# Matrix-memory gates: input and forget gates of a layer in one round of products over 36 weight columns

## What was changed

The gate weights get a tile of their own, `gate_w`, with 36 columns for each layer and feature tile: the input gate in columns 0 to 3, zeros in 4 to 31, the forget gate in columns 32 to 35. VectorE fills it once, for both layers, ahead of `lam_start` in the first feed-forward stage: one memset and two copies. A layer then has 8 gate products with 36 weight columns each, where it had 16 with 4 columns. They leave the input gate on partitions 0 to 3 and the forget gate on partitions 32 to 35 of the same 256 bank columns, and the bias additions read the second gate from there.

```diff
+        gate_w = sb("gate_w", [PARTS, 2 * KT, 32 + HEADS])
...
+        gate_w_ready = sem("gate_w_ready")
...
-                wif = P("w_if", l * KT * 2 * HEADS, KT * 2 * HEADS).rearrange("p (k c) -> p k c", k=KT)
-                for s in range(2):
-                    for k in range(KT):
-                        last = mm(bank[4][0:HEADS, s * TOK:(s + 1) * TOK], wif[:, k, s * HEADS:(s + 1) * HEADS], H[:, k, :],
-                                  start=k == 0, stop=k == KT - 1)
+                pe.wait_ge(gate_w_ready, 1)
+                for k in range(KT):
+                    last = mm(bank[4][0:32 + HEADS, 0:TOK], gate_w[:, l * KT + k, :], H[:, k, :], start=k == 0, stop=k == KT - 1)
                 last.then_inc(gates_done, 1)
...
+            def gates_apart():
+
+                did(v.memset(gate_w[:, :, :], 0.0))
+                both_gates = P("w_if", 0, 2 * KT * 2 * HEADS).rearrange("p (k c) -> p k c", k=2 * KT)
+                v.tensor_copy(gate_w[:, :, 0:HEADS], both_gates[:, :, 0:HEADS])
+                v.tensor_copy(gate_w[:, :, 32:32 + HEADS], both_gates[:, :, HEADS:2 * HEADS]).then_inc(gate_w_ready, 1)
+
             def lam_start():
+                gates_apart()
                 lam = P("lam", 0, 2 * KT)
                 v.scalar_tensor_tensor(lamt[:, 0, :], lam, -1.0, lam, ALU.mult, ALU.max).then_inc(abs_ready, 1)
...
                 for s in range(2):
-                    did(v.tensor_scalar(row(3 + s), bank[4][0:HEADS, s * TOK:(s + 1) * TOK],
+                    did(v.tensor_scalar(row(3 + s), bank[4][32 * s:32 * s + HEADS, 0:TOK],
                                         P("b_if", 2 * l + s)[0:HEADS, :], None, ALU.add))
```

## The program it belongs to

```python
for l in range(DEPTH):                       # DEPTH = 2
    h = rms_norm_2(x, norm_mix_g[l])         # 256 tokens x 1024
    z = h @ w_in[l]
    a_x, a_y, m_u, m_o, m_i, m_f, xa_q, gate_pre = split_columns(z)
    ...
    y_ml = mlstm_branch(m_u, m_o, m_i, m_f, ...)
...
def mlstm_branch(u, o_pre, i_pre, f_pre, ...):
    ...
    ig = i_pre.astype(jnp.float32) + b_i.astype(jnp.float32)   # 256 x 4
    fg = f_pre.astype(jnp.float32) + b_f.astype(jnp.float32)   # 256 x 4
    h = mlstm_chunkwise(q, k, v, ig, fg)
```

## Where the time went without the edit

| | |
|---|---|
| median of three runs | 3351.86 us (3351.82 to 3354.64) |
| the profiled execution's own time | 3351.75 us |
| its span | 3349.9 us, 52214 instructions |
| PE (TensorE matmul) busy | 3240.5 us, 97% |
| PEld (weight load, overlaps PE) | 2917.6 us, 87% |
| DVE (VectorE) | 1999.6 us, 60% |
| ACT (ScalarE) | 1652.3 us, 49% |
| POOL (GpSimd) | 1291.4 us, 39% |
| chain that ended last, by engine | PE 86%; DVE 5%; issue 4%; POOL 3%; ACT 2% |
| weight loads of line 991 (4 columns), min/median/max | 82/87/131 ns, 64 records |
| weight loads of line 722 (128 columns, fp32), mean | 190 ns, 1088 records |

### Profiler output for the unedited kernel

How to read it: one execution, slowest core, us unless ns; L and a number is a source line. 1 busy time by engine, 2 the same in 40 slices (tenths; PEclk the granted TensorE clock), 3 DMA queues, 4 the chain that set the end, 5 groups by cost and what they waited for, 6 DMA issues and landing times.

```text
span 3349.9 us, 52214 instructions
## 1 busy us (share of the span) xinstructions
PE 3240.5 (97%) x20284; PEld 2917.6 (87%) x20284; DVE 1999.6 (60%) x2041; ACT 1652.3 (49%) x1958; POOL 1291.4 (39%) x523
## 2 busy tenths in 40 slices
PE   7999999999799999999999999999999999999998
PEld 7998999998569989888999999897888888888886
DVE  4544644644434466171544472445998998998997
ACT  4333334332124335540433455413777777777775
POOL 6764687881018855340688773230000000000000
PEclk9999999999789999999999999999999999999999
DMA  5443454543225433344445443245988988988995
GB/s 220 168 151 139 165 186 152 187 176 138 76 76 183 181 139 139 126 151 141 174 177 187 154 160 140 108 157 199 372 337 341 372 338 338 372 339 339 371 340 202
DMA packets 96649, 704.23 MB, mean 210 GB/s; under 512 B 10736, under 2 KB 10736, under 8 KB 10896
## 3 DMA queue, kind: packets, MB, share of 16 engines
q1 hardware_dynamic: 96336, 701.31, 56.3%
q10 hardware_dynamic: 144, 1.05, 0.1%
q0 software_dynamic: 48, 0.13, 0.0%
HBM read 701.40 MB, written 1.05 MB: 210 GB/s over the span
## 4 chain that ended last, share of the span: by engine, by line
PE 86%; DVE 5%; issue 4%; POOL 3%; ACT 2%; DMA 0%; DVEq 0%; POOLq 0%; ACTq 0%
PE bank L611 21%; PE bank L612 21%; PE bank L613 21%; PE bank L722 8%; POOL half_lo L573 3%; DVE kept L2216 2%; PE bank L1013 2%; PE bank L719 1%; PE bank L1153 1%; PE bank L816 1%; PE bank L687 1%; PE bank L838 1%; PE bank L1199 1%; PE bank L1171 1%; PE bank L736 1%
## 5 line engine op out<-in xcount | busy, mean ns | idle before, releaser
L573 POOL TENSOR_TENSOR half_lo<-ring,half_hi 128x1024 fp32r<-128x1024 f32 x518 | 1290.5, 2498 | 917.6 <-ACT half_hi L1283 913.5
L1283 ACT ACTIVATE half_hi<-ring 128x1024 fp32r<-128x1024 f32 x518 | 544.6, 1057 | 763.1 <-PE bank L613 666.0
L611 PE MATMUL bank<-h_hi,half_hi 128*128 128x256 f32 x2928 | 839.2, 287 | 16.1 <-POOL half_lo L573 8.4
L612 PE MATMUL bank<-h_lo,half_hi 128*128 128x256 f32 x2928 | 831.0, 284 | 0.0
L613 PE MATMUL bank<-h_hi,half_lo 128*128 128x256 f32 x2928 | 830.8, 284 | 0.0
L611 PEld LDWEIGHTS bank<-h_hi,half_hi 128*128 128x128 f32 x2928 | 564.4, 193 | 23.5 <-issue 6.6
L612 PEld LDWEIGHTS bank<-h_lo,half_hi 128*128 128x128 f32 x2928 | 564.5, 193 | 0.7
L613 PEld LDWEIGHTS bank<-h_hi,half_lo 128*128 128x128 f32 x2928 | 564.4, 193 | 0.0
L1691 ACT ACTIVATE expert_parts<-ring 128x1024 fp32r<-128x1024 f32 x336 | 337.2, 1055 | 113.3 <-PE bank L613 113.3
L1691 ACT ACTIVATE expert_parts<-kept 128x1024 fp32r<-128x1024 f32 x336 | 337.1, 1054 | 83.8 <-PE bank L613 82.1
L611 PE MATMUL bank<-expert_parts,h_hi 128*128 128x512 f32 x896 | 359.3, 401 | 3.5 <-DVE expert_parts L2363 2.0
(11 more groups left out here) (332 smaller groups left out, 5004.0 us busy)
## 6 DMA issues: line engine op xcount, KB each, us to landing
ring<-stream SPq DMA_DIRECT2D x327, 1024.0 KB, 4.8
kept<-experts SPq DMA_DIRECT2D x168, 1024.0 KB, 7.0
ring<-experts SPq DMA_DIRECT2D x168, 1024.0 KB, 6.6
con<-consts SPq DMA_DIRECT2D x1, 1505.0 KB, 8.5
kept<-x_in SPq DMA_DIRECT2D x1, 1024.0 KB, 5.0
kept<-mem SPq DMA_DIRECT2D x1, 1024.0 KB, 16.5
lent<-mem SPq DMA_DIRECT2D x1, 1024.0 KB, 18.5
lent<-mem ACTq DMA_DIRECT2D x1, 1024.0 KB, 8.0
```

The lines of the kernel that those rows point to most:

```text
L573: nc.gpsimd.tensor_tensor(half_lo[:, h % HALVES, :], ring[:, u % RING, s * HALF:(s + 1) * HALF], half_hi[:, h % HALVES, :].bitcast(F32), A ...
L611: mm(dst, w_hi, x_hi, start=start, stop=False, skip_group_check=shared)
L612: mm(dst, w_hi, x_lo, start=False, stop=False, skip_group_check=shared)
L1283: nc.scalar.activation(half_hi[:, h % HALVES, :], ring[:, u % RING, s * HALF:(s + 1) * HALF], ACT.Copy).then_inc(hi_ready, 1)
```

## Measured

The edit hardly moved the run time (-0.19%).

The changed kernel took 3347.8 us (median of 20 runs, 3344.61 to 3350.18). Beside it the kernel before took 3353.76 us (20 runs, 3351.5 to 3357.02). The ratio is 0.9981, 95% interval 0.9975 to 0.9987, which is 0.19% or about 6.4 us faster.

What follows compares the result with a forecast made beforehand. TensorE was taken to bound the kernel where the change acts. Gains of 3.5 us in each layer, 7.0 us together, with nothing added for the padding, gave 3345.0 us, 8 in 10 between 3341.5 and 3349.0.

Steps and rivals of the forecast that it cites:

- 16 records fewer in each layer, 0.219 us each, 7.0 us in all: Gate products of both layers: 16 of 32 matmul records go at 0.219 us, 3.5 us a layer, 7.0 us together.
- 36 columns are loaded behind the matmuls as 4 are: Gate weight loads: even a 128-column load of 190 ns is below 219 ns, so 36 columns should hide too.
- In the first layer the slow records stay, and full-clock records go: First layer's gate stretch, granted clock 0.81: slow records come first and stay; 16 full-clock records go, 3.5 us.
- Nothing gives the gain back: Behind the gates: TensorE goes straight on, and VectorE's convolution moves forward by the same amount, so the gain stays.
- The padding fits into VectorE's idle time: At about 98 us: memset and two copies, 7 us at worst, within 8 us of VectorE idle time; nothing on the path.
- The rival of 3355 us: First stage: three operations of 2.4 us delay GpSimd and TensorE, convolution loses both layers' gain; 3355 us, no own chance given.

## Afterwards

### Why the prediction was right

The main cause of the gain is that TensorE makes 8 gate products a layer where it made 16. Each product leaves two records of 0.219 us at full clock. The two gate stretches, both on the chain that ended last (the waits and work that decide when the kernel ends), fell from 8.55 to 5.26 us and from 7.00 to 3.57 us, 6.72 us together. The kernel before with only the input gate's 8 products in each layer, 4 columns wide and without padding, measured the same ratio as the whole change (0.9981), and 16 products of 36 columns with the padding measured no gain (1.0004). Making the 16 narrow products twice cost 13.91 us in the two stretches, 0.217 us a record.

- **16 records fewer in each layer, 0.219 us each, 7.0 us in all.** Held: 6.72 us in the two profiles, 6.9 to 7.4 us between runs of equal mean granted clock (made at different times), 6.4 us by the ratio of all runs. That is 0.19% where 0.21% were forecast, so it fell just within 0.2%, which had a chance of 0.46, and not over it, which had 0.50.
- **36 columns are loaded behind the matmuls as 4 are.** Held. A load of 36 columns took 113 ns and one of 4 took 87, both below the 219 ns between matmul records; 32 wide records took 7.03 us and 32 narrow ones 7.00. The Trainium skill, page "TensorE: Matmul & The Clock Gate", section "LDWEIGHTS (loading the stationary operand)", says that a load costs its columns divided by 1.2, in ns. By that rule 32 more columns are an estimated 27 ns, and the trace agrees with 26. For a whole load the trace does not agree: the rule makes 30 ns of 36 columns and 3 ns of 4, where 113 and 87 ns were measured, and the measured ones count.
- **In the first layer the slow records stay, and full-clock records go.** Held nearly: 3.29 us went where 3.5 were forecast. Before, the granted clock was 0.50 from 1206.3 to 1209.2 us and 1.00 from 1209.5 us on; after, it was 0.50 from 1208.5 to 1211.6 us and 1.00 from 1211.9 us on. So the slow part stayed, and it was a little longer. The 16 records that are left there took 5.26 us, and 3.57 us in the second layer at clock 1.00.
- **Nothing gives the gain back.** Held. The time from the first gate stretch's end to the second's start was 689.35 us and is 689.41, and from there to the end 1438.69 and 1438.74. ScalarE's read of the first `mu` unit, behind which the convolution on VectorE starts, came 5.98 us after the end of the gate stretch both before and after (1220.84 - 1214.86 and 1219.76 - 1213.78). With the gate products made twice, 7 us more in each layer, the two times were 689.38 and 1438.67 us, so nothing is absorbed in that direction either.
- **The padding fits into VectorE's idle time.** Held for TensorE, but the step counted loosely. The bound was three operations of 2.35 us against two idle stretches of 2.76 and 5.23 us, yet only the first of them lies ahead of VectorE's next job. The new instructions took 4.6 us and still fitted ahead of it, because the small operation behind them fell from 2.35 to 0.16 us: together 4.76 us, where that operation and the idle time had been 5.11 us. The idle time shrank to 0.30 us; in the kernel with the padding alone it was gone, and 4.65 us of idle time ahead of the job after were left. TensorE paid nothing: it was busy for all 10.00 us from 100 to 110 us before, after and with the padding alone, and that last kernel took 3352.27 us beside 3354.53, ratio 0.9996. The changed kernel's first gate product did start 2.21 us later than before (1208.52 against 1206.31 us), but the kernel with 8 narrow products and no padding started it later still (1209.12 us), and in both the 128 fp32 records at 960 us had run slower, at a granted clock of 0.83 where it had been 1.00.
- **The rival of 3355 us**, in which small operations push the first stage back and the convolution takes the gain, showed nowhere: the padding alone did not push the first stage back, and the times behind each gate stretch stayed as they were.
- **The time, 3345.0 us against 3347.8.** The range held. 1.9 of the 2.8 us come from the base: the sum started at 3351.86 us, a median of three runs, and over 20 runs the kernel before has 3353.76. Between the two medians of 20 runs the change gained 5.96 us, where the forecast, rounded, had taken off 6.86. Of these 0.9 us, 0.14 are the two stretches, which gave 6.72 us; the rest fits the mix of granted clocks in the runs, but this is not shown, as the clock of those runs of the kernel before is not on record. Of the changed kernel's 20 runs, 4 had the highest mean clock, 8 the middle one and 8 the lowest, and their medians are 3344.98, 3347.29 and 3349.40 us. Whether the change itself moves this mix is not settled by so few runs.

### What to carry to other kernels

Where TensorE is on the chain throughout, products with few weight columns cost as much as wide ones. With 256 tokens as the moving operand, one record cost 7.00 / 32 = 0.219 us with 4 weight columns, 7.03 / 32 = 0.220 us with 36, and 27.91 / 128 = 0.218 us with the 128 of the products at 960 us, all at a granted clock of 1.00. So two small sets of weights on the same moving operand can share one round if their outputs may lie on different partitions. Here the second set was put at column 32; no run tries another place. Filling a padded tile once on an engine that has waits anyway cost nothing on the chain here. The safe room for it is the idle time ahead of that engine's next job. Idle time behind that job helps only if the job may come late; with the padding alone the first idle stretch was used up, and TensorE still lost nothing. With a gain of a few microseconds in three milliseconds, compare runs of equal mean granted clock and the stretches of the two traces, not two single spans: here the spans differ by 4.4 us, where equal clocks say 6.9 to 7.4.

### What the runs showed of the hardware beyond that

- The same 128 plain fp32 records took 27.91 us in one execution and 30.89 us in another, with granted clock 1.00 and 0.83 in the 20 us around their start. Just ahead of them, from 950 to 960 us, TensorE was busy 6.70 us of 10 in the first and 6.87 in the second, and from 930 to 940 us the granted clock was 0.50 in both; why it fell again in one of them only is not shown. Among six profiled executions the three with a mean granted clock of 0.984 had the fast stretch, and the three with 0.983 or 0.982 the slow one. The runs of the kernel before group the same way: medians of 3352.11, 3354.16 and 3356.78 us for a mean clock of 0.984, 0.983 and 0.982. Where the runs without a trace lost their time is not on record.
- From the first gate product on, only the gate stretches differ between the six profiled executions: 689.35 to 689.42 us lie between the two stretches, and 1438.67 to 1438.85 us behind the second.
- What a tiny VectorE operation takes goes with what GpSimd does beside it. The operation on 128x16 elements took 2.35 us before and 0.16 us after, when it came right behind a copy of 2.41 us. That copy ended at 99.91 + 2.41 = 102.32 us, and in the changed kernel's timeline of GpSimd three subtractions of 2.5 us each run from 94.71 us without a gap until 102.26:

```profile
94.71 7.55 POOL L575 TENSOR_TENSOR half_lo<-ring,half_hi 128x1024 fp32r<-128x1024 f32 x3 [5.92 <-ACT half_hi L1283]
103.83 2.41 POOL L575 TENSOR_TENSOR half_lo<-ring,half_hi 128x1024 fp32r<-128x1024 f32 x1 [1.57 <-ACT half_hi L1283]
```

  The Trainium skill, page "SBUF — State Buffer", section "Who interferes with whom", says that VectorE and GpSimd share a pair of ports as an exclusive lock, held for the whole instruction, and that copies in a two-port mode contend for it, as do operations with two SBUF inputs when the GpSimd instruction reads SBUF. The two ends, 0.06 us apart, agree with that. In the kernel with the padding alone the second copy took 0.18 us, and the operation behind it 2.35 us, until 99.74 + 2.35 = 102.09 us, where GpSimd's three subtractions ended at 102.06. No run takes GpSimd's work away, so the cause is the likely one and not shown. A few small instructions are thus not to be summed at the long duration of one: memset, two copies and the operation behind them took 4.76 us together in the changed kernel and 4.72 us with the padding alone, and in each only one of the last two had the long duration.
